# Reordering the last expert pairs of a mixture-of-experts layer and the loads behind them

**Trace summary.** One profiled execution on the slowest core, in us unless ns is written; L12 is line 12 of the kernel. 1 busy time (PEld: TensorE's weight loads), 2 busy tenths in 40 slices (PEclk: granted clock), 3 DMA queues, 4 the chain that ended last, 5 costly groups with the idle time before them and its releaser, 6 DMA issues.

```text
span 534.3 us, 6304 instructions
## 1 busy us (share of the span) xinstructions
PE 470.7 (88%) x2262; PEld 276.3 (52%) x2262; DVE 225.2 (42%) x565; ACT 147.8 (28%) x315; POOL 165.7 (31%) x157
## 2 busy tenths in 40 slices
PE   6999999999969998999989999987986869857982
PEld 4787777787735567888743333433332323312330
DVE  2104999999675644667511112211100110101297
ACT  4424343540476654113311111111110111101032
POOL 3352799890346762333111111111001110100000
PEclk9999999999997999999799999989997988979997
DMA  8944459204096006965899999999999999998813
GB/s 311 369 63 52 53 50 377 90 2 157 10 352 231 0 1 218 415 272 201 315 379 418 419 420 418 420 418 422 420 419 420 419 420 421 418 422 366 301 45 157
DMA packets 42440, 148.04 MB, mean 277 GB/s; under 512 B 11284, under 2 KB 15892, under 8 KB 30120
## 3 DMA queue, kind: packets, MB, share of 16 engines
q1 hardware_dynamic: 37992, 139.71, 69.3%
q0 software_dynamic: 4320, 7.82, 3.9%
q10 hardware_dynamic: 96, 0.08, 0.0%
HBM read 137.16 MB, written 18.35 MB: 291 GB/s over the span
## 4 chain that ended last, share of the span: by engine, by line
PE 54%; DMA 24%; DVE 7%; SPq 6%; issue 3%; ACT 3%; POOL 2%; DVEq 0%; POOLq 0%; ACTq 0%
PE bank L1342 20%; DMA wgu<-in_w_up_dram 17%; PE bank L1558 10%; PE bank L1416 7%; SPq L502 5%; DMA xe<-h_rows,row_from 4%; PE bank L1582 2%; PE bank L1362 2%; PE bank L1501 2%; PE bank L1310 2%; PE bank L1385 2%; DMA yg<-y_rows 2%; DMA y_rows<-ye,row_to 1%; DVE h L1248 1%; PE bank L1544 1%
## 5 line engine op out<-in xcount | busy, mean ns | idle before, releaser
L1558 PE MATMUL bank<-wgu,xeT 128*64 128x512 f32 x512 | 124.7, 643 | 32.7 <-DMA wgu<-in_w_up_dram 31.8
L1558 PEld LDWEIGHTS bank<-wgu,xeT 128*64 128x64 f32 x512 | 42.1, 147 | 104.5 <-issue 102.7
L1161 DVE TENSOR_TENSOR act_row<-bank,sil 128x256 f32<-128x256 f32 x16 | 6.8, 425 | 153.7 <-ACT sil L866 153.7
L723 POOL DMA_INDIRECT y_rows<-ye,row_to x14 | 14.1, 1008 | 180.5 <-PE bank L1544 130.5
L1582 PE MATMUL bank<-wd,actT 128*64 128x512 f32 x256 | 57.9, 593 | 0.7 <-ACT actT L873 0.7
L629 POOL TENSOR_TENSOR ring_low<-ring,wt_high 128x1024 fp32r<-128x1024 f32 x16 | 38.9, 2433 | 35.1 <-ACT wt_high L750 34.3
L866 ACT ACTIVATE sil<-bank 128x256 f32<-128x256 f32 x16 | 6.1, 384 | 153.5 <-PE bank L1558 153.5
L1582 PEld LDWEIGHTS bank<-wd,actT 128*64 128x64 f32 x256 | 19.8, 137 | 35.5 <-issue 35.5
L1342 PE MATMUL bank<-xT_high,wt_high 128*128 128x512 f32 (+1 forms) x136 | 34.0, 392 | 0.8 <-ACT xT_high L757 0.8
L1342 PE MATMUL bank<-xT_low,wt_high 128*128 128x512 f32 (+1 forms) x136 | 34.3, 394 | 0.0
L687 POOL TENSOR_SCALAR lg<-lg,rinv 128x128 f32<-128x128 f32 (+3 forms) x32 | 21.3, 665 | 38.9 <-DVE rinv L1037 38.8
(11 more groups left out here) (205 smaller groups left out, 705.4 us busy)
## 6 DMA issues: line engine op xcount, KB each, us to landing
wgu<-in_w_gate_dram SPq DMA_DIRECT2D x32, 1024.0 KB, 22.5
wgu<-in_w_up_dram SPq DMA_DIRECT2D x32, 1024.0 KB, 28.1
wd<-in_w_down_dram SPq DMA_DIRECT2D x32, 1024.0 KB, 28.8
ring<-in_w_in_dram SPq DMA_DIRECT2D x5, 2048.0 KB, 17.1
wo<-in_w_out_dram SPq DMA_DIRECT2D x2, 2048.0 KB, 8.0
y_rows<-zero SPq DMA_DIRECT2D x1, 4096.0 KB, 21.5
yg<-y_rows SPq DMA_DIRECT2D x8, 512.0 KB, 8.6
bias_rows<-brow SPq DMA_DIRECT2D x1, 2560.0 KB
```

The lines of the kernel that those rows point to most:

```text
L723: pool.indirect_dma_start(out=y_dram, out_offset=bass.IndirectOffsetOnAxis(ap=row_to[:, p:p + 1], axis=0), in_=ye[p % 2][:, :], in_offset= ...
L1558: ins = pe.matmul(bank[2 + i][half_rows(n), :], xeT[i][:, k, half_rows(n)], wgu[slots[n]][:, :, k, :], start=k == 0, stop=k == KD - 1)
```

**Starting point.**

- time, median of 3: 536.13 us (535.98 to 536.78)
- time of the profiled execution: 536.07 us
- span of the profile: 534.3 us
- TensorE matmul busy: 470.7 us (88%)
- VectorE busy: 225.2 us (42%)
- DMA busy share, 480 to 490 / 490 to 500 / 500 to 510 us: 0.93 / 0.68 / 0.91
- granted TensorE clock, 470 to 480 / 480 to 490 us: 0.66 / 1.00
- gate/up matmuls idle for their weights, whole span: 31.8 us
- SyncE's wait for the stored rows of pair 13: 8.3 us

**Task.**

```python
for e in range(N_EXPERTS):
    a = jax.nn.silu(t @ w_gate[e]) * (t @ w_up[e])
    y = y + combine[:, e:e + 1] * (a @ w_down[e])
...
h = layer_norm(DEEPNORM_ALPHA * h + ffn, ln2_g[l], ln2_b[l])
```

**Modification.** On TensorE, ScalarE and VectorE the down product of pair 13 and the (not entered) overflow branch now stand ahead of gate/up of pair 14. SyncE loads the down weights of pair 13 ahead of pair 14's gate/up weights. The gate/up weights of pairs 14 and 15 come in halves over k, with a semaphore for each half. The stored rows of tiles 0 and 1 are queued ahead of pair 15's down weights, and behind those come the parameters of the second norm and tiles 2 and 3. Tile 2's stored rows are added by TensorE matmuls with `by_weight`, no longer by VectorE. The placements of pair 14 move: tile 0 ahead of gate/up of pair 15, tile 1 behind it, tile 2 behind the down product. The overflow branch uses slot 0 for its weights and slot 1 for its rows.

```diff
@@ SyncE
+            def next_gate_up_by_halves(p):
+                sp.wait_ge(gu_ps, p + 1)
+                for i in range(2):
+                    for n in range(2):
+                        for s, src in enumerate((w_gate, w_up)):
+                            sp.dma_start(wgu[PAIR_SLOTS[p % 3][n]][:, s, 4 * i:4 * i + 4, :],
+                                         src[0, 2 * (p + 3) + n].rearrange("(p k) f -> p k f", p=P)[:, 4 * i:4 * i + 4, :]).then_inc(half_gu_in[p + 4 - LAST][i], 16)
...
             for p in range(PAIRS - 4):
-                if p + 1 < PAIRS - 4:
+                if p + 1 < PAIRS - 5:
                     next_gate_up(p + 1)
                 next_down(p)
-            next_gate_up(PAIRS - 4)
-            next_down(PAIRS - 4)
+                if p + 1 == PAIRS - 5:
+                    next_gate_up_by_halves(p + 1)
+            next_gate_up_by_halves(PAIRS - 4)
...
             for t in range(NT):
+                if t == 2:
+                    next_down(PAIRS - 4)
+                    sp.dma_start(g2[:, :], ln2_g[0].partition_broadcast(P)).then_inc(ln2_in, 16)
+                    sp.dma_start(b2[:, :], ln2_b[0].partition_broadcast(P)).then_inc(ln2_in, 16)
                 for c in range(2):
                     sp.dma_start(yg[t][c][:, :], y_dram[SEQ * c + P * t:SEQ * c + P * t + P, :]).then_inc(y_gathered[t], 16)
@@ VectorE (ScalarE alike)
                 rows_out(p + 2)
-                gated(p + 1)
-                y_out(p)
+                if p == LAST - 2:
+                    y_out(p)
+                    overflow()
+                    gated(p + 1)
+                else:
+                    gated(p + 1)
+                    y_out(p)
             y_out(LAST - 1)
...
             y_out(LAST)
-            add_stored(2)
             dve.wait_ge(ln2_in, 32)
@@ TensorE, gate_up
                 for k in range(KD):
+                    if p >= LAST - 1 and k % 4 == 0:
+                        pe.wait_ge(half_gu_in[p + 1 - LAST][k // 4], 64)
@@ TensorE, loop over pairs
                 rows(p + 2)
-                gate_up(p + 1)
-                down(p)
+                if p == LAST - 2:
+                    down(p)
+                    overflow()
+                    gate_up(p + 1)
+                else:
+                    gate_up(p + 1)
+                    down(p)
@@ TensorE, end
+            place_rows(0, STORED)
             gate_up(LAST)
-            place_rows(0, STORED)
+            place_rows(1, STORED)
             transpose_act(LAST)
-            place_rows(1, STORED)
             down(LAST)
+            place_rows(2, STORED)
             for t in range(2):
                 place_rows(t, LAST)
-            place_rows(2, STORED)
+            stored_rows(2)
             place_rows(2, LAST)
```

More of the change, by code:

```diff
@@ L146, in layer_kernel @@
         square = at("square", SLOT + 16 * KB, [D])
[L147 to L150, removed]
+        o_rowsT = at("o_rowsT", SLOT, [KD, SEQ])
+        o_sil = at("o_sil", SLOT + 16 * KB, [ME, SEQ])
+        o_act = at("o_act", SLOT + 20 * KB, [ME, SEQ])
+        OSLOT = 0
         o = 6 * SLOT
@@ L176, in layer_kernel @@
         place_w = at("place_w", o + 10 * KB, [NT, 2, CAP])
-        by_weight = at("by_weight", o + 10 * KB, [2, P])
+        by_weight = at("by_weight", o + 10 * KB, [2, 2, P])
         sil = [at(f"sil{i}", o + 4 * KB + KB * i, [DE]) for i in range(2)]
@@ L360, in layer_kernel @@
         gu_in_slot = [sem(f"gu_in_slot{j}") for j in range(SLOTS)]
+        half_gu_in = [[sem(f"half_gu_in{p}_{i}") for i in range(2)] for p in (LAST - 1, LAST)]
         down_in_slot = [sem(f"down_in_slot{j}") for j in range(SLOTS)]
@@ L585, in _ @@
                     load_down(e, OSLOT, o_w_in)
+                sp.wait_ge(o_added, NE * NT + 1)
+            for i in range(2):
+                sp.wait_ge(y_stored[i], 16 * (STORED // 2))
+            for t in range(NT):
+                if t == 2:
+                    next_down(PAIRS - 4)
+                    sp.dma_start(g2[:, :], ln2_g[0].partition_broadcast(P)).then_inc(ln2_in, 16)
+                    sp.dma_start(b2[:, :], ln2_b[0].partition_broadcast(P)).then_inc(ln2_in, 16)
+                for c in range(2):
+                    sp.dma_start(yg[t][c][:, :], y_dram[SEQ * c + P * t:SEQ * c + P * t + P, :]).then_inc(y_gathered[t], 16)
             ov = out[0].rearrange("(t p) d -> t p d", p=P)
@@ L879, in y_out, with overflow @@
                 act.activation(ye[p % 2][:, 512:], bank[5][:, :], ACT.Copy).then_inc(y_hi, 1)
+            def overflow():
+                act.wait_ge(count_ready, 1)
+                with act.If(act.value_load(mosti[0:1, 0:1], min_val=0, max_val=SEQ) > CAP):
+                    for t in range(NT):
+                        for k in range(2):
+                            act.wait_ge(o_rowsT_ps, 2 * t + k + 1)
+                            act.activation(o_rowsT[:, 4 * k:4 * k + 4, P * t:P * t + P], bank[k][:, :].rearrange("p (k t) -> p k t", k=4),
+                                           ACT.Copy).then_inc(o_rowsT_ready, 1)
+                    with act.Fori(0, NE) as e:
+                        act.wait_ge(o_gu_ps, e + 1)
+                        act.wait_ge(o_act_ready, e + 1)
+                        for m in range(ME):
+                            act.activation(o_sil[:, m, :], bank[m][:, :], ACT.Silu).then_inc(o_silu_ready, 1)
             for t in range(NT):
@@ L900, in _ @@
                 rows_out(p + 2)
-                silu(p + 1)
-                y_out(p)
+                if p == LAST - 2:
+                    y_out(p)
+                    overflow()
+                    silu(p + 1)
+                else:
+                    silu(p + 1)
+                    y_out(p)
                 act_out(p + 1)
@@ L907, in _ @@
             y_out(LAST - 1)
[L909 to L920, removed]
             silu(LAST)
@@ L1175, in rows_out, with overflow @@
                 dve.tensor_copy(xeT[i][:, 4:8, :], bank[1][:, :].rearrange("p (k t) -> p k t", k=4)).then_inc(xeT_dve, 1)
+            def overflow():
+                with dve.If(dve.value_load(mosti[0:1, 0:1], min_val=0, max_val=SEQ) > CAP):
+                    dve.wait_ge(rank1_ready, 2)
+                    for t in range(NT):
+                        dve.tensor_scalar(scr[:, :], hot[:, t, 0, :], wt[:, t, 0:1], None, ALU.mult).then_inc(o_chain, 1)
+                        dve.wait_ge(o_chain, 3 * t + 1)
+                        dve.scalar_tensor_tensor(out=scr[:, :], in0=hot[:, t, 1, :], scalar=wt[:, t, 1:2], in1=scr[:, :],
+                                                 op0=ALU.mult, op1=ALU.add).then_inc(o_chain, 1)
+                        dve.wait_ge(o_chain, 3 * t + 2)
+                        dve.scalar_tensor_tensor(out=over[:, t, :], in0=rank1[:, t, :], scalar=float(CAP), in1=scr[:, :],
+                                                 op0=ALU.is_gt, op1=ALU.mult).then_inc(o_chain, 1)
+                        dve.wait_ge(o_chain, 3 * t + 3)
+                    dve.sem_inc(o_added, 1)
+                    dve.sem_inc(o_act_ready, 1)
+                    with dve.Fori(0, NE) as e:
+                        dve.wait_ge(o_added, e * NT + 1)
+                        dve.tensor_copy(over_e[:, :], over[:, :, bass.ds(e, 1)].rearrange("p t o -> p (t o)")).then_inc(o_weight_ready, 1)
+                        dve.wait_ge(o_silu_ready, e * ME + ME)
+                        dve.wait_ge(o_y_ps, e * NT + 1)
+                        for m in range(ME):
+                            ins = dve.tensor_tensor(o_act[:, m, :], bank[2 + m][:, :], o_sil[:, m, :], ALU.mult)
+                        ins.then_inc(o_act_ready, 1)
+                        dve.wait_ge(o_weight_ready, e + 1)
+                        for t in range(NT):
+                            dve.wait_ge(o_y_ps, e * NT + t + 2)
+                            for c in range(2):
+                                hv = h[:, t, 512 * c:512 * c + 512]
+                                ins = dve.scalar_tensor_tensor(out=hv, in0=bank[4 + 2 * (t % 2) + c][:, :], scalar=over_e[:, t:t + 1], in1=hv,
+                                                               op0=ALU.mult, op1=ALU.add)
+                            ins.then_inc(o_added, 1)
             dve.wait_ge(count_ps, 1)
@@ L1205, in _ @@
                     dve.wait_ge(placeT_ps, KEPT)
-                    for c in range(2):
-                        ins = dve.tensor_scalar(by_weight[:, c, :], ident[:, :], wt[:, NT - 1, c:c + 1], None, ALU.mult)
+                    for i in range(2):
+                        for c in range(2):
+                            ins = dve.tensor_scalar(by_weight[:, i, c, :], ident[:, :], wt[:, NT - 2 + i, c:c + 1], None, ALU.mult)
                     ins.then_inc(by_weight_ready, 1)
                 rows_out(p + 2)
-                gated(p + 1)
@@ L1211, in _ @@
-                y_out(p)
-            y_out(LAST - 1)
[L1215 to L1243, removed]
@@ L1245, in add_stored @@
```

(62 more changed lines are left out.)

**Estimate beforehand.** Bound by the weight stream near 420 GB/s: 504 + 3.65 plus 18.0 us on TensorE put the last tile at 525.7 against 526.0 before. Stated gain 0.5 to 1.5 us, forecast 535.0 us, 80% range 532.4 to 538.0.

**Outcome.** New time over old: 1.0055, so slower.

The changed kernel took 540.11 us (median of 12, 537.9 to 541.6), the kernel before 536.45 us in the same runs (median of 12, 535.31 to 539.41). The ratio is 1.0055, 95% interval 1.0038 to 1.0071: slower by about 3 us by the ratio, while the two medians lie 3.7 us apart. The profiled execution of the changed kernel took 538.93 us, with a span of 537.2 us; before, it took 536.07 us, with a span of 534.3 us. So the profiles show 2.9 us of the loss.

What follows compares the result with a forecast made beforehand.

Steps and rivals of the forecast that it cites:

- the sum: Tail from pair 15's down product: weights at 504 us, product 3.65 us, then 18.0 us on TensorE; last tile complete at 525.7.
- a landing at 504 us: Pair 15's down weights, behind 2 MB of stored rows, land about 504 us: 494.2 plus 4 MB at 420 GB/s.
- the 1.2 us by which the product was to start sooner: Pair 15's down product: gains about 1.2 us, with weights at about 504 us against its earlier start at 505.14.
- 3.6 us for tile 2's rows: Behind pair 15's down product: tile 2's stored rows, newly on TensorE, take 3.6 us of its 18.0 us.
- The rival's 537.8 us: Pair 15's product: TensorE idles about 4 us, clock falls, product and placements take 2.7 us more; slower by over 0.2%: 0.19.
- the end of the stream moves little: End of the load stream: late DMA engines stay full, so it moves little; down weights at 502 would give 533.5 us.
- The chain behind the product: TensorE after pair 15's down product: placements and stored rows, 1.8 x 3 + 3.6 + 1.8 + 3.6 + 3.6 = 18.0 us.
- VectorE, freed of 2.59 us of additions: VectorE in the tail: loses 2.59 us of additions but then waits for TensorE at the last tile.

**Why the prediction was wrong.**

**The main cause.** The change put pair 15's down weights behind 2 MB of stored rows. The product that needs them therefore started no sooner than before (505.03 against 505.14 us), although all of TensorE's work ahead of it had moved forward. TensorE had nothing to do for 3.69 us, its granted clock fell from 1.00 to 0.50, and the product took 6.32 us, not 3.65. From there to the last tile only TensorE is on the chain, so the 2.67 us went into the time in full. With eight matmuls on the identity put into that idle time, and nothing else changed, the product took 3.65 us and the ratio to the kernel before was 1.0005 (0.9980 to 1.0030), for 1.0055 (1.0038 to 1.0071) without them. So the fall of the clock accounts for about 0.5 points, which is the whole loss as far as these intervals can tell.

"The Trainium skill", page "TensorE: Matmul & The Clock Gate", section "HAM oscillation — how this bites in real kernels", says the same of another kernel: a wait for a DMA between two bursts of matmuls brings the clock down, and the next burst begins at the low rate. This case's trace agrees: 0.50 granted from 504 to 510 us, behind 3.69 us of waiting.

**The step that failed: the sum priced pair 15's product at full clock.** It added 3.65 us for that product to a landing at 504 us; measured were 6.32 us. The forecast was 535.0 us with a range to 538.0. The fall of the clock stood in it only as a rival: 537.8 us for the case in which TensorE idles about 4 us, falls to the lower clock and loses 2.7 us. The idling (3.69 us) and the cost (2.67 us) came as described, so the mechanism was seen and the weight was wrong: slower got a chance of 0.19. The kernel before had shown gate/up, 7.09 us at full clock, longer behind such idle times:

```profile
372.61 8.78 PE L1558 MATMUL bank<-wgu,xeT 128*64 128x512 f32 x32 [3.85 <-DMA wgu<-in_w_up_dram]
...
439.37 9.81 PE L1558 MATMUL bank<-wgu,xeT 128*64 128x512 f32 x32 [5.13 <-DMA wgu<-in_w_up_dram]
```

An idle time of the length that the sum itself made belonged into the sum. It was made by two things: pair 15's gate/up ended 2.15 us sooner, and one placed tile (1.8 us) had moved from behind it to ahead of it.

**The forecast was lower than its own sum.** The sum had the last tile complete at 525.7 us, against 526.0 for the last read before. That is a gain of 0.2 to 0.3 us, some 535.8 us, and not the 0.5 to 1.5 us and the 535.0 us that were stated; the 1.2 us by which the product was to start sooner stood against 3.6 us for tile 2's rows, newly on TensorE. In the kernel before VectorE set the end. TensorE's last placements were over 1.4 us ahead of that last read:

```profile
520.96 3.60 PE L1646 MATMUL bank<-ye,placeT 128*128 128x512 f32 x8
```

The changed kernel with its product at full clock would have read the last half tile at 528.85 - 2.67 = 526.18 us by an estimate from its trace, no sooner than before, and the kernel with the filling matmuls was indeed level (536.62 us). So even without the fall of the clock no gain shows.

**The rival's 537.8 us was too low as well.** The kernel took 540.11 us. Of these 2.3 us, some 0.8 us come from the forecast it was built on, as just said, and 1.2 us from the profiled execution, which lay that much under the median. No trace shows why the median execution was longer than the profiled one.

**The down weights' landing was sized a little too early.** The sum had 504 us (4 MB at 420 GB/s behind 494.2, when pair 15's gate/up weights had landed before); they landed at 504.94. That took 0.9 of the 1.2 us that the product was to gain. The expectation behind it, that the end of the stream moves little, held: the mean rate fell some 4 us sooner than before, but the last transfers ended at 510 to 512 us in both kernels. Even at full clock the product would have ended near 508.7, against 508.8 before.

**The chain behind the product was sized well.** The prediction had 18.0 us of TensorE work; the trace has 17.4 us from the product's end to the last placement (511.34 to 528.72). It also said rightly that VectorE, freed of 2.59 us of additions, would only wait for TensorE: in the changed kernel VectorE idled 4.77 us ahead of the first tile, and 1.17 us ahead of the last. With tile 2's rows given back to VectorE the kernel took 537.42 us, ratio 1.0019 (0.9995 to 1.0043), though the product still took 5.35 us in that profile. That is 0.36 points less than the changed kernel, but the intervals meet, so what TensorE's 3.4 added microseconds cost in time is not shown. With those rows on VectorE and the filling matmuls as well, the kernel took 535.71 us, ratio 0.9987 (0.9961 to 1.0014), 0.68 points less. VectorE then waited 2.11 us for tile 2's stored rows, at the end of the queue, until 510.48, and read the last half tile at 526.08, again no sooner than before.

**Where the gain of the reordering went.** Pair 15's gate/up ended 2.15 us sooner (499.20 for 501.35). TensorE was through with all of its work ahead of the product 3.8 us sooner than before (501.34 against 505.2), and nearly all of that became waiting for the down weights. The stored rows of tile 0, for whose sake those weights were put back, were already there when VectorE came to them: it began adding at 500.00 without a wait. With the down weights loaded first the product started at 499.60, TensorE idled 0.68 us ahead of it at a granted clock of 1.00, and the kernel took 536.02 us, ratio 0.9992 (0.9968 to 1.0016), level with the kernel before. There the additions of tiles 0 and 1 held back VectorE's copy of pair 15's result, 2.8 us behind the product's end. So in each of these versions something else came last, and none was shown to be faster than the kernel before. What the half loads or the moved product of pair 13 are worth alone was not tried.

"The Trainium skill", page "DMA: Bandwidth & Descriptors", section "Queues, rings and completion order", states that each DMA engine takes a ring's descriptors in order. The traces agree so far as they show it: behind the stored rows the down weights landed at 504.94 us, and with only their place in the queue moved ahead of those rows TensorE found them there at 499.60. What each single DMA engine did is not shown.

**What to carry to other kernels.**

When a change moves work forward but leaves the start of the next product where its load puts it, it makes an idle time of that length; price the matmuls behind it at the low clock, not only the wait. In the order of a full load queue, put first what the engine on the final chain waits for, and check in the trace that the load that is put first would be used when it lands: here the order with the down weights first took 0.63 points less than the other, though neither was shown to be faster than the kernel before. Work may be moved to another engine only if that engine has slack up to the end: VectorE was relieved of 2.6 us here, and TensorE, which then set the end, got 3.4 us more.

**What was unexpected of the hardware.**

The idle time just before a matmul does not by itself tell whether it runs at the low clock. Ahead of the second half of pair 14's gate/up TensorE idled 1.93 us in two kernels, whose programs are the same up to there: in the changed kernel the half took 5.35 us, in the one with the filling matmuls, which come later, 3.65 us. In the kernel before, a shorter idle time stood ahead of a slower gate/up within one trace:

```profile
355.21 8.78 PE L1558 MATMUL bank<-wgu,xeT 128*64 128x512 f32 x32 [2.29 <-DMA wgu<-in_w_up_dram]
...
388.82 7.09 PE L1558 MATMUL bank<-wgu,xeT 128*64 128x512 f32 x32 [2.67 <-DMA wgu<-in_w_up_dram]
```

The granted clock was 0.54 from 356 to 358 us and 1.00 from 388 to 392 us. In the kernel with tile 2 on VectorE the idle time ahead of the last product was longer (4.28 us) than in the changed kernel (3.69 us), and yet its product was shorter (5.35 against 6.32 us), and the clock was granted in full up to 506 us:

```profile
504.00:506.00 2.00, 0.29 (x2) 0.23 (x4) 1.28 (x1) 0.00 (x0) 0.00 (x0) 1.00 0.73 297
506.00:508.00 2.00, 2.00 (x8) 0.72 (x6) 0.00 (x0) 0.00 (x0) 0.00 (x0) 0.53 0.26 107
508.00:510.00 2.00, 2.00 (x8) 0.67 (x6) 0.69 (x1) 0.00 (x0) 0.00 (x0) 0.62 0.13 53
```

These are stretches of 2 us of that kernel, with the granted clock third from the right. The cost of this one idle time thus was 1.7 us in one profile and 2.7 us in the other. Why the same idle time costs nothing in one trace and something in another stays open, and how often each occurs over the executions was not measured.
